# Two layers of sequence mixer and gated MLP on 8 cores: four segments of 512 tokens, each mixer woven with another segment's MLP

## What was changed

Segments of 512 tokens instead of 1024, four of them, the sample tokens with the first (chunks of 288 columns). Three residual streams are on chip at a time. The mixers are put in the order of `MIX`, and in slot n mixer n is issued together with the MLP that follows mixer n-1. Every engine's program for a mixer and for an MLP is now a generator that yields after each step ("tick"); `slot_order` gives one order of mixer and MLP ticks for a slot, spread evenly over the mixer's ticks (`slot_order` takes of the weights only how many there are), and `weave` issues it alike on every engine. The two have PSUM banks, arena parts and weight rings of their own: banks 0 to 3 and a ring of four slots for the MLP, banks 4 to 7 and a ring of five for the mixer, all loaded through the same GpSimd queue. The MLP has two banks each for gate and up projection. All weights are loaded once per segment, so twice as often; the tables of the S5 mixer are read back from memory in four parts per segment. The norm ahead of the MLP is computed in the tail of the mixer. The cast of mixer C's state moves from ScalarE to GpSimd, and its sigmoid is computed by a tanh. Where the two groups of heads of mixer C overlapped before (group 0's chunk steps were issued among group 1's projections), they now follow each other. The core of the diff, without the lines of the old functions that it removes:

```diff
 KT = 8
 SEQ = 2048
-NSEG = 2
+NSEG = 4
 SEGT = SEQ // NSEG
 NSMP = 64
 NSS = 16
 W0 = SEGT + NSMP
+NT = SEGT // 128
+NC8 = SEGT // 8
+NCH = SEGT // 64
 DFF = 2816
 FT = DFF // 128
 EPS = 1e-6
-ARENA_WORDS = 40464
+XWORDS = 4096
+MRING, FRING = 5, 4
+MIX_WORDS = 15392
+FFN_WORDS = 11728
+ARENA_WORDS = MRING * 1024 + MIX_WORDS + FRING * 1024 + FFN_WORDS
 MAGIC = 12582912.0
 TWO_PI_INV = float(1.0 / (2.0 * np.pi))
 C1 = 6.28125
 C2 = 0.0019353071795864769
 PI = float(np.pi)
 RET_GAMMA = [1.0 - 2.0 ** (-5.0 - h) for h in range(4)]
+
+MIX = [("A", 0), ("A", 1), ("C", 0), ("A", 2), ("C", 1), ("A", 3), ("C", 2), ("C", 3)]
+FFN = [(s, 0 if kind == "A" else 1) for kind, s in MIX]
+B0, B1, B2, B3 = 4, 5, 6, 7
+
...
+
+def ffn_of(seg, layer):
+    return FFN.index((seg, layer))
+
+
+def width(seg):
+    return W0 if seg == 0 else SEGT
+
+
+def spans(seg):
+
+    return [(0, 288), (288, 288)] if seg == 0 else [(0, 512)]
...
+def ffn_load_pool(K, n, i):
+    if i >= FFN_ITEMS:
+        n, i = n + 1, i - FFN_ITEMS
+    if n == len(FFN):
+        return
+    layer = FFN[n][1]
+    src = K.wgu_d[layer, i] if i < FT else K.wd_d[layer, i - FT]
+    K.nc.gpsimd.dma_start(out=K.fring[ffn_slot(n, i)], in_=src).then_inc(K.D["wffn_in%d" % ffn_slot(n, i)](n, i), 16)
...
+def ffn_pe(K, n):
+    nc, S, L = K.nc, K.S, K.F
+    seg, layer = FFN[n]
     sp = spans(seg)
+    last = len(sp) - 1
+    before = 8 * len(spans(FFN[n - 1][0])) - 4
+
     for f in range(FT):
+        K.pe.wait_ge(K.D["wffn_in%d" % ffn_slot(n, f)], n, f)
+        w = K.fring[ffn_slot(n, f)].rearrange("p (g k n) -> p g k n", g=2, k=KT)
+        for ci, (c0, wd) in enumerate(sp):
+            u = unit(seg, f, ci)
+            if u >= 2:
+                K.pe.wait_ge(S["f_lin"], n, u - 2)
+            elif n > 0:
+                K.pe.wait_ge(S["f_x"], n - 1, before + u)
             for k in range(KT):
                 if f == 0:
+                    K.pe.wait_ge(S["n_h"], n, k, ci)
+                ins = nc.tensor.matmul(K.ps[u % 2][:, 0:wd], lhsT=w[:, 0, k, :], rhs=L.hT[:, k, c0:c0 + wd], start=k == 0, stop=k == KT - 1)
+            ins.then_inc(S["f_gate"](n, f, ci), 1)
+        yield
+        for ci, (c0, wd) in enumerate(sp):
+            u = unit(seg, f, ci)
+            if u >= 2:
+                K.pe.wait_ge(S["f_act"], n, u - 2)
+            elif n > 0:
+                K.pe.wait_ge(S["f_x"], n - 1, before + 2 + u)
             for k in range(KT):
+                ins = nc.tensor.matmul(K.ps[2 + u % 2][:, 0:wd], lhsT=w[:, 1, k, :], rhs=L.hT[:, k, c0:c0 + wd], start=k == 0, stop=k == KT - 1)
+            ins.then_inc(S["f_up"](n, f, ci), 1)
+        yield
+    units = unit(seg, FT, 0)
     for mo in range(KT):
+        for ci, (c0, wd) in enumerate(sp):
             m = mo * len(sp) + ci
+            b = m % 4
+            if m >= 4:
+                K.pe.wait_ge(S["f_x"], n, m - 4)
+            else:
+                K.pe.wait_ge(S["f_lin"] if b < 2 else S["f_act"], n, units - 2 + (units + b) % 2)
             for f in range(FT):
+                t = mo * FT + f
+                K.pe.wait_ge(K.D["wffn_in%d" % ffn_slot(n, FT + t // 16)], n, FT + t // 16)
+                w = K.fring[ffn_slot(n, FT + t // 16)][:, (t % 16) * 128:(t % 16) * 128 + 128]
                 if mo == 0:
+                    K.pe.wait_ge(S["f_act"], n, unit(seg, f, ci))
+                ins = nc.tensor.matmul(K.ps[b][:, 0:wd], lhsT=w, rhs=L.actT[:, f, c0:c0 + wd], start=f == 0, stop=f == FT - 1)
+                if f == 10 and last == 0:
+                    yield
+            ins.then_inc(S["f_down"](n, m), 1)
+            yield
+    yield
...
+def ffn_act(K, n):
+    nc, S, L = K.nc, K.S, K.F
+    seg, layer = FFN[n]
     sp = spans(seg)
     last = len(sp) - 1
     cw2 = CL["convw"][0] + (layer * 3 + 2) * FT
     cbo = CL["convb"][0] + layer * FT
     for f in range(FT):
+        gb, cb = L.gb[f % 2], L.cb[f % 2]
+        if f >= 2:
+            K.act.wait_ge(S["f_conv"], n, f - 2)
         if seg > 0:
+            nc.scalar.copy(out=gb[:, 0:2], in_=K.tails[:, layer, :, f]).then_inc(S["f_copy"]("halo", n, f), 1)
+        else:
+            if f == 0:
+                K.act.wait_ge(K.D["conv0_in"], layer)
+            nc.scalar.copy(out=L.ext[f % 2][:, :, 0:2], in_=L.bufT[:, f, :].rearrange("p (s j) -> p s j", j=2)).then_inc(S["f_copy"]("ext", "in", n, f), 1)
+        for ci, (c0, wd) in enumerate(sp):
+            n1 = min(wd, SEGT - c0)
+            u = unit(seg, f, ci)
+            K.act.wait_ge(S["f_gate"], n, f, ci)
+            nc.scalar.copy(out=gb[:, 2 + c0:2 + c0 + n1], in_=K.ps[u % 2][:, 0:n1]).then_inc(S["f_copy"](n, f, ci), 1)
+            if n1 < wd:
+                nc.scalar.copy(out=L.ext[f % 2][:, :, 2:6], in_=K.ps[u % 2][:, n1:wd].rearrange("p (s t) -> p s t", t=4)).then_inc(
+                    S["f_copy"]("ext", n, f), 1)
             if ci == last:
                 if seg > 0:
+                    K.act.wait_ge(S["f_copy"], "halo", n, f)
+                nc.scalar.copy(out=K.tails[:, layer, :, f], in_=K.ps[u % 2][:, n1 - 2:n1]).then_inc(S["f_copy"]("tails", n, f), 1)
             if f >= 2 and ci == 0:
+                K.act.wait_ge(S["f_act"], n, unit(seg, f - 2, last))
+            nc.scalar.activation(out=cb[:, c0:c0 + wd], in_=K.ps[u % 2][:, 0:wd], func=AF.Identity, bias=K.consts[:, cbo + f:cbo + f + 1],
+                                 scale=K.consts[:, cw2 + f:cw2 + f + 1]).then_inc(S["f_lin"](n, u), 1)
+        if seg == 0:
+            K.act.wait_ge(S["f_copy"], "ext", n, f)
+            nc.scalar.copy(out=L.bufT[:, f, :].rearrange("p (s j) -> p s j", j=2), in_=L.ext[f % 2][:, :, 4:6]).then_inc(S["f_copy"]("ext2", n, f), 1)
+        yield
+        K.act.wait_ge(S["f_conv"], n, f)
+        nc.scalar.activation(out=cb[:, 0:width(seg)], in_=cb[:, 0:width(seg)], func=AF.Silu).then_inc(S["f_silu"](n, f), 1)
+        yield
+    for i in range(FFN_TAIL):
+        yield
...
+def a_ticks(seg):
+
+    cols = [("col", j) for j in range(12)]
+    V, Y, v, g, sc, ok, yt = [[(name, i) for i in range(5)] for name in ("V", "Y", "v", "g", "sc", "ok", "yt")]
+    w = ("w", 0)
+    if seg > 0:
+        out = cols[0:6] + [V[0]] + cols[6:8] + [V[1]] + cols[8:10] + [V[2]] + cols[10:12] + [V[3], v[0], w, Y[0], g[0], Y[1], v[1], w, Y[2], w, Y[3], w, ("ge", 0)]
+        out += [sc[0], g[1], ok[0], v[2], sc[1], yt[0], g[2], ok[1], v[3], sc[2], yt[1], g[3], ok[2], w, sc[3], yt[2], w, ok[3], w, w, w, yt[3]]
+        return out + [("glu", 0), ("glu", 1), ("glu", 2)]
+    out = cols[0:12] + [("it", 0)]
+    out += [v[0], g[0], sc[0], v[1], g[1], ok[0], v[2], sc[1], yt[0], g[2], ok[1], v[3], sc[2], yt[1], g[3], ok[2], v[4], sc[3], yt[2], g[4], ok[3], sc[4]]
+    out += [("rs", s) for s in range(4)] + [yt[3]]
+    for ft in range(4):
+        out += [V[ft], ("rs", 4 + 2 * ft), ("rs", 5 + 2 * ft)]
+    out += [("kk", 0)] + [("rs", s) for s in range(12, 16)] + [("ro", 0)] + Y[0:4] + [("ge", 0), ("ss", 0), ("rf", 0), yt[4]]
+    return out + [("glu", 0), ("glu", 1), ("glu", 2)]
...
+def a_weights(seg):
+
+    return [1 if seg == 0 else 0.5 if kind == "col" else 1 for kind, i in a_ticks(seg)]
...
+def c_ticks(seg):
+
+    out = []
+    for g in range(2):
+        out += [(g, kind, i) for kind, i in hg_items(seg)]
+        out += [(g, "P", 0)] + [(g, "S", ch) for ch in range(NCH)] + [(g, "E", i) for i in range(2)]
+        if seg == 0:
+            out += [(g, "U", s) for s in range(NSS)] + [(g, "W", i) for i in range(2)]
+    return out
...
+def c_weights(seg):
+    return [0.5 if kind in "FVQG" else 1 for g, kind, i in c_ticks(seg)]
...
+def hg_step_pe(K, n, g, kind, i):
+    if kind == "P":
+        hg_sc_pe(K, n, g, 0)
+        hg_kv_pe(K, n, g, 0)
+    if kind == "S":
+        p, half = i // 2, i % 2
+        if half == 0 and p > 0:
+            hg_ss_pe(K, n, g, p - 1)
+        hg_o_pe(K, n, g, i)
+        if i + 1 < NCH:
+            hg_kv_pe(K, n, g, i + 1)
+        if half == 1 and p < 3:
+            hg_sc_pe(K, n, g, p + 1)
+    if kind == "E" and i == 0:
+        hg_ss_pe(K, n, g, 3)
...
+def hg_s16_pool(K, n, g, ch):
+    S, seg = K.S, MIX[n][1]
+    K.pool.wait_ge(S["h_st"], seg, g, ch)
+    K.pool.wait_ge(S["h_o"], seg, g, ch)
+    K.nc.gpsimd.tensor_copy(out=flat(K.Shgb[:, HH * g:HH * g + HH, :]), in_=flat(K.Shg[:, HH * g:HH * g + HH, :])).then_inc(S["h_s16"](seg, g, ch), 1)
...
+def mix_weights(n):
+    out = [0.5] * NORM_TICKS if n in FINAL else []
+    if n < len(MIX):
+        kind, seg = MIX[n]
+        out += [1] * (kind == "A") + [0.5] * NORM_TICKS + (a_weights(seg) if kind == "A" else c_weights(seg))
+    return out
...
+def slot_order(n):
+
+    w = [1] * len(mix_weights(n))
+    if n == 0:
+        return "m" * (len(w) + TAIL_TICKS)
+    out, total, acc, done = [], sum(w), 0.0, 0
+    for x in w:
+        while done < FFN_MAIN and done * total <= acc * FFN_MAIN:
+            out.append("f")
+            done += 1
+        out.append("m")
+        acc += x
```

(237 more changed lines are left out.)

2710 lines of the change are left out of this document (1336 added, 1374 removed).

## The computation

```python
def _trunk(x, pos, ...):                       # x_prompt: (8, 2048, 1024); x_sample: (128, 4, 1024)
    for layer in range(2):
        h = _rmsnorm(x, p['norm_mix'][layer])
        if layer % 2 == 0:                     # "A": S5 recurrence (512 wide) + retention (4 heads of 128)
            y, ... = _ab_mixer(h, pos, ...)    # h @ w_in (1024 x 2560), both mixers, @ w_out (1024 x 1024)
        else:                                  # "C": HGRN2 recurrence, 8 heads of 128 x 128
            y, st = _hgrn_mixer(h, ...)        # h @ w_in (1024 x 4096), recurrence, @ w_out (1024 x 1024)
        x = x + y
        h = _rmsnorm(x, p['norm_ffn'][layer])
        y, buf = _conv_ffn(h, conv[layer], ...)
        x = x + y
    return _rmsnorm(x, p['norm_final']), ...

def _conv_ffn(h, buf, w_gate, w_up, conv_w, conv_b, w_down):      # 1024 -> 2816 -> 1024
    gpre = h @ w_gate
    ext = jnp.concatenate([buf, gpre], axis=1)
    conv = conv_b + conv_w[0] * ext[:, 0:l] + ...                 # causal, width 3, along the tokens
    return (jax.nn.silu(conv) * (h @ w_up)) @ w_down, ext[:, l:]
```

## Where the time went without the edit

| | |
|---|---|
| time, median of 3 runs (lowest, highest) | 2657.57 us (2557.61, 2704.06) |
| profiled execution, span of its slowest core | 2541.4 us (the eight cores: 2527.3 to 2541.4) |
| mean granted TensorE clock, by core | 0.839 to 0.848 |
| busy: TensorE, VectorE, ScalarE, GpSimd | 2012.9 (79%), 1228.8 (48%), 980.6 (39%), 327.7 us (13%) |
| chain that ended last, by engine | TensorE 60%, VectorE 15%, ScalarE 10%, issue 7%, DMA 3% |
| DMA | 175.60 MB, mean 69 GB/s; HBM read 246.02 MB |

### One profiled run, no edit

One profiled execution on the slowest core, in us unless ns is written; L12 is line 12 of the kernel. 1 busy time (PEld: TensorE's weight loads), 2 busy tenths in 40 slices (PEclk: granted clock), 3 DMA queues, 4 the chain that ended last, 5 costly groups with the idle time before them and its releaser, 6 DMA issues.

```text
span 2541.4 us, 33013 instructions; the slowest of 8 cores (2527.3 to 2541.4 us)
## 1 busy us (share of the span) xinstructions
PE 2012.9 (79%) x10953; PEld 1078.3 (42%) x10953; DVE 1228.8 (48%) x2424; ACT 980.6 (39%) x1875; POOL 327.7 (13%) x442
## 2 busy tenths in 40 slices
PE   2576867999877678779999486389998776589995
PEld 0243643666434346636665133134443333334442
DVE  6876454663342435536641476446613344346622
ACT  2255214661343432125631355235504444325511
POOL 4834000000010110000000014000000111100000
PEclk9887568999987775589999598589998987589997
DMA  6060543432321114343415730344233311034323
GB/s 140 19 139 25 139 85 64 74 59 50 67 42 34 34 43 128 108 75 63 71 38 87 238 67 9 79 73 75 51 58 61 58 26 34 9 66 79 61 47 89
DMA packets 118068, 175.60 MB, mean 69 GB/s; under 512 B 14720, under 2 KB 86528, under 8 KB 117120
## 3 DMA queue, kind: packets, MB, share of 16 engines
q0 software_dynamic: 27360, 105.92, 24.7%
q1 hardware_dynamic: 82096, 63.38, 8.8%
q10 hardware_dynamic: 8448, 4.20, 0.6%
HBM read 246.02 MB, written 32.76 MB: 110 GB/s over the span
## 4 chain that ended last, share of the span: by engine, by line
PE 60%; DVE 15%; ACT 10%; issue 7%; DMA 3%; POOL 2%; SPq 0%; DVEq 0%; ACTq 0%; POOLq 0%
PE ps L292 13%; PE ps L286 13%; PE ps L309 12%; PE ps L1904 5%; PE ps L1566 5%; DVE arena L225 3%; PE ps L1895 3%; ACT arena L190 2%; DVE Shg L2164 2%; PE ps L2243 2%; PE ps L753 2%; PE ps L1255 1%; PE ps L2080 1%; PE ps L2079 1%; DVE arena L795 1%
## 5 line engine op out<-in xcount | busy, mean ns | idle before, releaser
L286 PE MATMUL ps<-arena 128*128 128x384 bf16 (+2 forms) x1760 | 346.6, 347 | 12.2 <-DVE arena L225 9.4
L292 PE MATMUL ps<-arena 128*128 128x384 bf16 (+2 forms) x1760 | 335.2, 346 | 0.0
L309 PE MATMUL ps<-arena 128*128 128x384 bf16 (+2 forms) x1760 | 314.8, 342 | 0.0
L190 ACT ACTIVATE arena<-xT 128x384 bf16<-128x384 f32 (+2 forms) x200 | 90.8, 541 | 422.0 <-DVE xT L399 313.8
L286 PEld LDWEIGHTS ps<-arena 128*128 128x128 bf16 x1760 | 172.8, 98 | 171.7 <-issue 35.2
L1904 PE MATMUL ps<-arena 128*128 128x384 bf16 (+2 forms) x960 | 212.8, 379 | 35.4 <-DVE arena L1971 13.9
L292 PEld LDWEIGHTS ps<-arena 128*128 128x128 bf16 x1760 | 174.2, 99 | 146.8 <-issue 8.4
L309 PEld LDWEIGHTS ps<-arena 128*128 128x128 bf16 x1760 | 172.2, 98 | 142.0
L374 DVE SCALAR_TENSOR_TENSOR arena<-arena,consts_sb 128x512 f32<-128x512 f32 (+2 forms) x176 | 131.9, 750 | 189.9 <-ACT arena L344 189.9
L225 DVE SCALAR_TENSOR_TENSOR arena<-xT,consts_sb,arena 128x384 bf16<-128x384 f32 (+5 forms) x200 | 135.5, 756 | 128.3 <-ACT arena L203 128.3
L399 DVE TENSOR_TENSOR xT<-xT,ps 128x384 f32<-128x384 f32 (+2 forms) x80 | 47.5, 594 | 263.8 <-PE ps L309 263.8
(11 more groups left out here) (244 smaller groups left out, 2604.4 us busy)
## 6 DMA issues: line engine op xcount, KB each, us to landing
arena<-wgu POOLq DMA_DIRECT2D x88, 512.0 KB, 5.1
arena<-wd POOLq DMA_DIRECT2D x32, 704.0 KB, 6.5
arena<-wc POOLq DMA_DIRECT2D x32, 512.0 KB, 7.1
arena<-wab POOLq DMA_DIRECT2D x20, 512.0 KB, 12.8
arena<-wo POOLq DMA_DIRECT2D x16, 512.0 KB, 6.9
arena<-hg SPq DMA_DIRECT2D x32, 256.0 KB, 3.5
hg_s<-arena SPq DMA_DIRECT2D x32, 256.0 KB, 2.8
arena<-ret SPq DMA_DIRECT2D x16, 256.0 KB, 4.5
```

The lines of the kernel that those rows point to most:

```text
L190: K.nc.scalar.activation(out=K.L.sq2[ci % 2][:, k, 0:n], in_=K.xT[:, k, c0:c0 + n], func=AF.Square).then_inc(K.S["m_sq"](seg, idx, ci, k), 1)
L286: ins = nc.tensor.matmul(K.ps[ci][:, 0:n], lhsT=w[:, 0, k, :], rhs=L.hT[:, k, c0:c0 + n], start=k == 0, stop=k == KT - 1)
L292: ins = nc.tensor.matmul(K.ps[3 + ci][:, 0:n], lhsT=w[:, 1, k, :], rhs=L.hT[:, k, c0:c0 + n], start=k == 0, stop=k == KT - 1)
L309: ins = nc.tensor.matmul(K.ps[b][:, 0:n], lhsT=w[:, f, :], rhs=L.actT[:, f, c0:c0 + n], start=f == 0, stop=f == FT - 1)
```

## Timing with the edit

Run time went up by 8.1%.

The changed kernel is slower: 2757.42 us median of five runs (2752.20 to 2840.78) against 2657.57 us (2557.61 to 2709.76). Among the runs that the comparison uses, the ratio is 1.0811, 95% interval 1.0776 to 1.0846; the before column's median lies higher than that ratio says because some executions of both kernels are longer with one die at a lower clock, and those are left out. The profiled execution spans 2755.9 us, against 2541.4.

A forecast was written before the change was run, and what follows sets the result against it. TensorE was taken to bind, not VectorE or ScalarE. First slot 270 us, seven woven slots 1830 (1527 plus 20% for waits) and last slot 145 gave about 2245 us, range 2080 to 2450.

The forecast's parts named there:

- scaled the mixers by the token: Slots 1 to 7: mixers of half the tokens cost TensorE three times 90, three times 121, once 345 - 121: 857 us.
- The first mixer: Slot 0, the first mixer alone with table setup and sample states: 415 less half of 290, 270 us.
- Loads of ScalarE's function tables: ScalarE's table loads become more frequent; no size given.
- The MLP's matmuls fill the gaps: Slots 1 to 7: another segment's MLP matmuls fill mixer gaps; 1527 us if nothing waits, 1830 with 20% allowed.
- at the MLP's 0.97: Slots 1 to 7: mixer work of 857 us at clock near 0.77 takes about 680 at the MLP's 0.97.
- Weight traffic: GpSimd queue q0: twice as many weight loads, 628 us doubled to about 1250 within some 2200, in short rings.
- The recurrence and its cast: Mixer C: 32 chunk steps waited 60.9 us for the state chain, including ScalarE's 617 ns cast, now on GpSimd.
- The last MLP with the norm: Last slot, an MLP alone with the final norm: 250/2 + 20 = 145 us.
- The prediction's own way to be slower: Engines wait for each other each tick and doubled loads miss slots: woven slots 310 us, total about 2590 us.

## Review

### Why the prediction failed

It said 2245 us and "faster"; the time was 2757 us and 8.1% more than before.

- **The main cause: cut into four segments and rearranged, the kernel takes 428 us longer before anything overlaps, and the weave wins back only 214 of them.** The prediction scaled the mixers by the token: it took half of a mixer's time and of its TensorE time for half of its tokens, and put the cost of the cut at nothing. With the four segments, rings and layouts of the changed kernel but no weave, the profiled execution spanned 2969.7 us, against 2541.4 before: some 349 us lost in the mixers and 89 in the MLPs, and 9 won at the final norm. With the weave it spanned 2755.9 us. That leaves 215 us, and is the whole of the outcome. The prediction had in effect wanted 296 us from the weave (2541 less 2245). So of the 511 us that it fell short, 428 are the cost of the cut and 83 are missing from the weave. The cost of the cut is the step that failed.
- **Where the 428 us come from, by the trace.** Three quarters of them, 327 us, are idle time of TensorE, which waits for other engines and for transfers. The first mixer took 378 us with about half of the tokens, where 270 had been predicted, and TensorE was idle 205 us of it, more than the 163 us of the whole long mixer before; table setup, the sample states and their transfers do not shrink with the prompt's tokens, which is the likely reason. In mixer C the transposes of the keys waited 106 us in all for VectorE; before, with 1024 tokens, that wait was 0.9 us (and 17.1 us for the transposes of the sample tokens). There a projection had two chunks, and the chunk steps of one group of heads were issued among the projections of the other. The MLP's first matmul now waits for a norm of one chunk of 512 with nothing beside it: 68.5 us in all, against 9.4 before (the weave took it back to 10.3). Within the MLPs the up projection was idle 37.8 us, 27.5 of them for VectorE's product, and the down projection 31.1 us, 24.7 of them for its weights; neither had waited before. In mixer A two transfers, table parts and the shuffled inputs, kept TensorE waiting 35.5 and 33.0 us; the table parts were not read back before. Loads of ScalarE's function tables went from 97 to 201 with the weave (147 without), as the prediction had said they would. How much of the 428 us belongs to the segment's length and how much to the rearrangement (groups one after the other, tables read back, PSUM banks and rings split between mixer and MLP) was not separated by a run and stays open.
- **"The MLP's matmuls fill the gaps": only partly.** Slots 1 to 7, each one mixer woven with one MLP, hold work that takes 1503 + 932 = 2435 us when issued one after the other; woven they take 2224. Idle time of TensorE fell from 617 to 435 us, where 303 had been allowed. Every engine takes mixer and MLP in one fixed order, and a mixer step that waits holds up the piece of the MLP behind it. With TensorE alone taking that piece first, the kernel took 2683 and 2692 us in place of 2757, which shows this part. Giving the MLP's share to the serial steps instead, still behind them, made it 2817 to 2837 us.
- **TensorE's work "at the MLP's 0.97": missed, the second size that was off.** In slots 1 to 7 the prediction took 1704 us of TensorE work and had the dense MLP lift the mixers to the full clock, which was to leave 1527. The same work took 1818 us unwoven and 1789 us woven: 114 us more than the scaling by the token gave, and 29 us won by the weave in place of 177. TensorE's clock shows two levels in these traces, 1.2 and 2.4 GHz. The slots had 0.76 to 0.89 of the full clock, about 660 us at the half clock (twice the length times one less the clock column, summed), against 898 for the same work unwoven; but now MLP matmuls ran in those stretches. Counted from the trace, 802 of the 5280 MLP matmuls began at the half clock, against 87 before and 140 without the weave. The MLP's three lines were busy 1155 us, against 997 before and 1027 unwoven; that gives back 128 of the 159 us by which all other matmuls had become shorter. At 1509.8 us, for one, the clock fell while TensorE waited from 1505.8 to 1510.7 us for VectorE. The Trainium skill, "TensorE: Matmul & The Clock Gate", section "HAM oscillation — how this bites in real kernels", describes such falls between bursts of matmuls with a wait, there for a DMA, between them; this fall agrees.
- **Weight traffic: right in size, small in effect.** With an eighth of the bytes on nearly every load the kernel took 2700 to 2703 us in place of 2752 to 2758. The queue's time came as predicted, 45.1% of the span or 1243 us against 1250, but over 2756 us and not 2200.
- **The recurrence and its cast: no cost seen at TensorE.** The prediction put the 60.9 us that the chunk steps waited down to the state chain; 53.9 of them ended with the cast of the state and 7.0 with another product on VectorE. The cast took 613 ns in the median on GpSimd, as the 617 ns on ScalarE. TensorE's wait for it fell from 71.7 us in the whole kernel to 8.9; the waits moved to the transposes.
- **The last MLP with the norm**: 155 us against 145 predicted.
- The prediction's own way to be slower, woven slots of 310 us, came out: they average 318 us. Of its two reasons the engines' waiting for each other is borne out (74 us by moving TensorE's piece of the MLP ahead) and late loads are a small part (some 55 us with nearly all of the traffic gone). The first slot's extra 107 us was not foreseen there.

### What to carry to other kernels

Before a kernel is cut into shorter stretches to make room for overlap, price its serial chains per stretch, not per token: a version that is cut but not overlapped shows what the overlap has to win back first, 428 us here. In a static weave, where each engine issues in one fixed order, filler belongs ahead of the step that waits, on the engine that waits; filler behind it is not issued until that wait is over. Dense matmuls set among waits may take the low clock themselves rather than lift it: 802 of 5280 began at the half clock here, against 140 without the weave.

### What was not expected of the hardware

TensorE can look busy and be at the half clock. Two stretches of 10 us in one woven slot of the changed kernel:

```profile
1552.00:1562.00 10.00, 9.65 (x45) 4.19 (x44) 4.58 (x12) 5.23 (x8) 4.26 (x6) 0.50 0.34 56
1572.00:1582.00 10.00, 10.00 (x48) 4.57 (x47) 3.82 (x5) 6.54 (x13) 1.05 (x2) 1.00 0.86 150
```

The columns are length, busy time and number of PE, PEld, DVE, ACT and POOL, the granted clock, the DMA share and GB/s. The first holds chunk steps of mixer C (matmuls of 64 and 128 columns, and one of 512) with 13 MLP matmuls of 512 columns between them, the second projections and MLP matmuls, all of 512 columns. Both are busy over 96%, with 45 and 48 matmuls; the clock is 0.50 in one and 1.00 in the other. The clock had fallen at 1550.8 us, and in the 10 us up to 1551 TensorE was busy 8.81 us with no wait as long as 1 us, so a long wait is not needed for a fall. So busy time and the clock column have to be read together: in the kernel without the weave TensorE was busy longer (2114 us) than in any other, at the lowest mean clock (0.803 to 0.812 by core).
